# Weight blocks in halves of 1 MB, six row slots for eight, three more kept blocks, and a new order of the work

## The edit

A weight block is loaded in two halves (one packet per partition and half) through two buffers of 1 MB for four of 0.5 MB. The ring has six slots for eight. The room of two slots goes to a third buffer for kept blocks, so that q1 of layer 0, u1 of layer 1 and v of layer 2 are loaded once instead of twice. The durations and the picture of the wire in the scheduler are changed, so the fixed order of the work on every engine, and which rows the vector engine adds itself, come out anew.

```diff
-RING = 8
+RING = 6
-QUARTER = WBLK // 4
-STREAM = 4
+PIECE = WBLK // 2
+STREAM = 2
...
-US = {"quarter": 1.95, "quarter_T": 2.1, ... "gain": 1.8, "score": 1.2, "av": 1.8, "key": 1.0,
...
+US = {"quarter": 1.95, "quarter_T": 2.05, ... "gain": 2.0,
+      "score": 1.1, "av": 1.25, "key": 1.1, "take": 0.62, ... "rope": 2.95,
...
 KEPT = [[(0, "out0"), (1, "c0")],
         [(0, "out1"), (1, "u0"), (2, "q")],
-        [(0, "qkv2"), (0, "q0"), (1, "c1"), (2, "k")],
+        [(0, "q0"), (1, "c1"), (2, "k")],
+        [(0, "qkv2"), (0, "q1"), (1, "u1"), (2, "v")],
         [(0, "qkv0")],
         [(0, "qkv1")]]
...
-def quarters(name):
+def halves(name):
     if name == "ups":
-        return [(0, 768), (768, 768), (1536, 1024)]
-    size = 832 if name == "lat" else QUARTER
-    return [(j * size, size) for j in range(4)]
+        return [(0, 1536), (1536, 1024)]
+    size = 1664 if name == "lat" else PIECE
+    return [(0, size), (size, size)]
...
-    return s, {"bra": "bra1", "brb": "brb1"}.get(name, name), j
+    return s, {"bra": "bra1", "brb": "brb1"}.get(name, name), 2 * j + 1
...
-GB = 423.0
+GB = 421.0
+LOAD = 3.2
...
-    def gathered(at):
-        wire[0] = max(wire[0], at) + 1e3 * 1.0486 / GB
-        return wire[0] + WIRE
-    def transfer(at, mb):
-        own = 1e3 * mb / GB
-        waiting = max(0.0, wire[0] - at)
-        wire[0] = max(wire[0], at) + own
-        return at + own + min(own, waiting) + WIRE
+    def sent(at, queue, mb, what):
+        wire["coming"].append((at, queue, 1e3 * mb / GB, what))
+        wire["coming"].sort(key=lambda x: x[0])
+    def wire_rate():
+        return 0.5 if wire["rows"] and wire["loads"] else 1.0
...
-        wkeep = sb("wkeep", [P, 2, WBLK])
-        wbuf = sb("wbuf", [P, STREAM, QUARTER])
+        wkeep = sb("wkeep", [P, 3, WBLK])
+        wbuf = sb("wbuf", [P, STREAM, PIECE])
...
-                    w = weights(s, name, part)
+                    w = weights(s, name, piece(name, part))
                     cols = 416 if name == "lat" else BLK
                     for i in range(2):
                         k = 2 * part + i
-                        mm = nc.tensor.matmul(bank[:, 0:cols], fT[:, t, k, :], w[:, i * cols:(i + 1) * cols],
+                        mm = nc.tensor.matmul(bank[:, 0:cols], fT[:, t, k, :], w[:, k % 4 * cols:(k % 4 + 1) * cols],
```

More of the change, by code:

```diff
@@ L106, in chunk_heads @@
     return slice(first, first + 2 * hg - 1, 2)
[L112 to L116, removed]
+US = {"quarter": 1.95, "quarter_T": 2.05, "lat_part": 1.6, "small": 0.9, "branch": 0.95, "turn": 0.65, "gain": 2.0,
+      "score": 1.1, "av": 1.25, "key": 1.1, "take": 0.62, "rms": 1.65, "norm": 1.8, "sq": 1.45, "root": 0.35, "rope": 2.95,
+      "soft": 1.85, "end": 1.75, "add": 0.75, "conv": 4.5, "gates": 1.45, "rope2": 5.2, "rope3": 3.5, "lat": 1.0,
+      "branches": 0.75, "topA": (2.65, 2.65, 1.5), "topB": (1.95, 2.2, 1.9), "topC": (1.95, 2.55, 0.7), "gate": 1.05,
+      "y": 2.1, "x": 1.3, "dot": 1.32, "angles": 2.5, "load": 1.28, "hop": 0.06}
 def parts_of(name):
@@ L201, in dense @@
             new = taken(f"qkv{i}", first, *after)
-            sq = put("DVE", "sq", f"qk{i}", US["sq"], new, *[(0, "rope", f"qk{i}", 0)] * s)
+            sq = put("DVE", "sq", f"qk{i}", US["sq"], new, *[(0, "rope", f"qk{i}", 0), (0, "exp", "win_s3", 0)] * s)
             root = put("ACT", "root", f"qk{i}", US["root"], sq, table="sqrt")
@@ L233, in dense @@
             up = taken(n, lat, us=US["small"] * (1 + (n == "uq0")))
-        rope = put("DVE", "rope", "mla", US["rope2"], up)
+        rope = put("DVE", "rope", "mla", US["rope3"], up)
         for n in ("mla_q0", "mla_q1", "mla_k0", "mla_k1"):
@@ L243, in dense @@
             for n in range(2):
-                merged = put("DVE", "branch", f"{e}{n}", US["branches"], both[n])
+                merged = put("DVE", "branch", f"{e}{n}", US["branches"] * (1 + (e == "brb")), both[n])
         turned("mrg0", merged)
@@ L341, in last_use @@
     if name == "ups":
-        return s, "uv" if j == 2 else "uq1", 0
-    return s, {"bra": "bra1", "brb": "brb1"}.get(name, name), j
+        return s, "uv" if j else "uq1", 0
+    return s, {"bra": "bra1", "brb": "brb1"}.get(name, name), 2 * j + 1
 def loads():
@@ L352, in block @@
             what = "kept" if kept_place(layer(s), name) else "w"
-            out.extend((what, s, name, j) for j in range(len(quarters(name))))
+            out.extend((what, s, name, j) for j in range(len(halves(name))))
     for s in range(STEPS):
@@ L393, in before_load, with piece @@
     return last_use(TILES * l, name, j)
[L396 to L400, removed]
+def piece(name, part):
+    return int(name in ("uk", "uv")) if name[0] == "u" and len(name) > 1 and name[1] in "qkv" else part // 2
 def last_part(name):
@@ L445 @@
 WIRE = 2.2
+LOAD = 3.2
 def schedule():
-    done = {("x", 0): 7.0, ("x", 1): 20.0}
+    done = {}
     work, ahead = opening()
@@ L456, in schedule @@
     order = {e: [] for e in ("PE", "ACT", "DVE")}
-    free = dict.fromkeys(("PE", "ACT", "DVE", "POOL", "SP"), 0.0)
+    free = dict.fromkeys(("PE", "ACT", "DVE", "POOL", "SP", "wire"), 0.0)
     rows = {"dots": 0, "gates": 0, "y": [], "adds": [], "X": 0, "gathers": 0, "loads": 0, "finals": 0}
-    table, wire = [None], [0.0]
+    table, wire = [None], {"at": 0.0, "rows": [], "loads": [], "coming": []}
     landed, slot_free, loaded = {}, {}, {}
@@ L463, in schedule, with wire_next, wire_moves @@
     closed = {"acc": {}, "tp": {}, "sc": {}}
-    def gathered(at):
-        wire[0] = max(wire[0], at) + 1e3 * 1.0486 / GB
-        return wire[0] + WIRE
-    def transfer(at, mb):
-        own = 1e3 * mb / GB
-        waiting = max(0.0, wire[0] - at)
-        wire[0] = max(wire[0], at) + own
-        return at + own + min(own, waiting) + WIRE
+    def sent(at, queue, mb, what):
[3 more added lines that the diff above has]
+        return 0.5 if wire["rows"] and wire["loads"] else 1.0
+    def wire_next():
+        ends = [wire["at"] + wire[q][0][0] / wire_rate() for q in ("rows", "loads") if wire[q]]
+        return min(ends + [max(wire["at"], x[0]) for x in wire["coming"][:1]], default=None)
+    def wire_moves(at):
+        rate = wire_rate()
+        for q in ("rows", "loads"):
+            if wire[q]:
+                wire[q][0][0] -= (at - wire["at"]) * rate
+        wire["at"] = at
+        for q in ("rows", "loads"):
+            if wire[q] and wire[q][0][0] < 1e-6:
+                what = wire[q].pop(0)[1]
+                place = landed if q == "rows" else done if what[0] == "x" else loaded
+                place[what] = at + (WIRE if q == "rows" else LOAD)
+                return
+        _, q, us, what = wire["coming"].pop(0)
+        wire[q].append([us, what])
     def bank_opened(key):
@@ L528, in ready @@
                 block = block_of(name)
[L529 to L532, removed]
+                where = loaded_for(s, block), block, piece(name, part)
+                if where not in loaded:
+                    return None
+                at = max(at, loaded[where])
             if kind == "key":
@@ L560, in candidates @@
                     yield max(at) + US["hop"], 0, ("gather", n)
+            return
+        if engine == "wire":
+            if wire_next() is not None:
+                yield wire_next(), -1, None
             return
@@ L605, in run @@
     def run(engine, start, item):
+        if engine == "wire":
+            wire_moves(start)
+            return
         if engine == "POOL":
@@ L609, in run @@
             free["POOL"] = start + 1.3
-            landed[n] = gathered(start + 1.3)
+            sent(start + 1.0, "rows", 1.0486, n)
             return
@@ L614, in run @@
             rows["loads"] += 1
[L615 to L622, removed]
+            free["SP"] = start + 0.45
+            mb = 0.5243 * halves(name)[j][1] / D if what in ("w", "kept") else \
+                {"keys": 0.33, "x": 0.524, "const": 0.7}.get(what, 0.07)
+            sent(start + 0.5, "loads", mb, ("x", s) if what == "x" else ("keys", KEYS.index((s, int(name))))
+                 if what == "keys" else (s, name, j))
             return
@@ L807, in build @@
         qkv_new = [big[:, 0:1280], ring[:, RING - 1, 0:1280]]
-        kept = [caches[:, 1040:1040 + WBLK], wkeep[:, 0, :], wkeep[:, 1, :],
+        kept = [caches[:, 1040:1040 + WBLK], wkeep[:, 0, :], wkeep[:, 1, :], wkeep[:, 2, :],
                 ring[:, 0:2, :].rearrange("p a n -> p (a n)"), ring[:, 2:4, :].rearrange("p a n -> p (a n)")]
@@ L826, in build @@
         w_in = [sem(f"w_in{i}") for i in range(STREAM)]
-        kept_in = [[sem(f"kept_in{i}_{j}") for j in range(4)] for i in range(len(KEPT))]
+        kept_in = [[sem(f"kept_in{i}_{j}") for j in range(2)] for i in range(len(KEPT))]
         k_in = [sem("k_in0"), sem("k_in1")]
@@ L943, in _ @@
                     number = [n for n, _ in W_BLOCKS[layer(s)]].index(name)
-                    first, size = quarters(name)[j]
```

(18 more changed lines are left out.)

## What the kernel has to compute

```python
def peer_ffn_2(h, w_query, sub_keys_1, sub_keys_2, expert_u, expert_v):
    def chunk(xc):                                # 128 tokens
        q = (xc @ w_query).reshape(PEER_TOKEN_CHUNK, PEER_HEADS, 2, PEER_HALF)
        s1 = jnp.einsum('thd,hnd->thn', q[:, :, 0], sub_keys_1).astype(jnp.float32)
        s2 = jnp.einsum('thd,hnd->thn', q[:, :, 1], sub_keys_2).astype(jnp.float32)
        v1, i1 = lax.top_k(s1, PEER_TOPK)
        v2, i2 = lax.top_k(s2, PEER_TOPK)
        ...
        best, pos = lax.top_k(cand, PEER_TOPK)
        idx = jnp.take_along_axis(cand_idx, pos, axis=-1)   # 8 heads x 16
        g = jax.nn.softmax(best, axis=-1)
        u = expert_u[idx]
        act = jax.nn.gelu(jnp.einsum('td,thkd->thk', xc, u).astype(jnp.float32), approximate=False)
        w = (g * act).astype(h.dtype)
        return jnp.einsum('thk,thkd->td', w, expert_v[idx])
    ...

def second_block(...):
    ...
        merged = (jax.nn.sigmoid(gate_a) * (y_a @ w_branch_a[layer])
                  + jax.nn.sigmoid(gate_b) * (y_b @ w_branch_b[layer]))
        x = x + merged @ w_out[layer]
        x = x + peer_ffn_2(rms_norm(x, ffn_norm_g[layer]), w_peer_query[layer], ...)
```

## Baseline

| | before |
|---|---|
| median of 3 runs | 2382.01 us (2380.86 to 2385.78) |
| profiled execution: its time, its span | 2380.57 us, 2378.6 us |
| bytes moved, mean rate | 945.00 MB, 397 GB/s |
| PE, DVE, ACT, POOL busy | 75%, 72%, 38%, 40% |
| granted TensorE clock, mean | 0.92 |
| chain that ended last: DMA, PE, DVE, ACT | 52%, 23%, 13%, 7% |

### Its profile

One profiled execution on the slowest core, in us unless ns is written; L12 is line 12 of the kernel. 1 busy time (PEld: TensorE's weight loads), 2 busy tenths in 40 slices (PEclk: granted clock), 3 DMA queues, 4 the chain that ended last, 5 costly groups with the idle time before them and its releaser, 6 DMA issues.

```text
span 2378.6 us, 20718 instructions
## 1 busy us (share of the span) xinstructions
PE 1772.5 (75%) x6022; PEld 918.7 (39%) x6022; DVE 1722.0 (72%) x3620; ACT 909.5 (38%) x2610; POOL 948.1 (40%) x772
## 2 busy tenths in 40 slices
PE   9887788778775067886877677887667779888776
PEld 5642435326451045642323232642233355222222
DVE  4488888878679987678886486788659768864444
ACT  3244653343133231234442552244256224443333
POOL 0134553235335554333444252254325424444342
PEclk9999889998898589999999879899988989999999
DMA  5599999999999999999999899999989999999997
GB/s 206 177 419 421 422 421 419 417 421 418 417 368 416 422 420 418 416 417 420 421 408 417 319 417 417 397 421 421 417 318 408 419 416 395 421 422 421 422 421 318
DMA packets 151816, 945.00 MB, mean 397 GB/s; under 512 B 17631, under 2 KB 17815, under 8 KB 53399
## 3 DMA queue, kind: packets, MB, share of 16 engines
q0 software_dynamic: 110592, 805.36, 82.1%
q1 hardware_dynamic: 41110, 138.33, 14.9%
HBM read 942.57 MB, written 1.05 MB: 397 GB/s over the span
## 4 chain that ended last, share of the span: by engine, by line
DMA 52%; PE 23%; DVE 13%; ACT 7%; issue 4%; POOL 1%; DVEq 0%; ACTq 0%; SPq 0%; POOLq 0%
DMA ring<-in_uv,idx 39%; DMA wbuf<-in_wts 13%; PE y L1195 10%; DVE ring L1588 5%; PE acc L1077 5%; PE acc L1070 4%; DVE x L1579 4%; POOL ring L981 1%; ACT diag L1369 1%; ACT L1356 1%; ACT wgt L1359 1%; PE y L1077 1%; PE tp L1124 1%; ACT ge L1356 1%; ACT L1316 0%
## 5 line engine op out<-in xcount | busy, mean ns | idle before, releaser
L981 POOL DMA_INDIRECT ring<-in_uv,idx x768 | 947.9, 1234 | 1402.6 <-PE y L1195 923.7
L1195 PE MATMUL y<-ring,diag 128*128 128x512 f32 x2052 | 1056.0, 652 | 399.7 <-ACT diag L1369 388.2
L1588 DVE CUSTOM_DVE_ANT_0 ring<-ring,h 128x1024 f32<-128x1024 f32 x768 | 932.4, 1221 | 372.6 <-DMA ring<-in_uv,idx 371.1
L1195 PEld LDWEIGHTS y<-ring,diag 128*128 128x128 f32 x2052 | 385.3, 203 | 1005.5 <-ACT diag L1369 645.3
L1356 ACT ACTIVATE ge<-a 128x1 f32<-128x1 f32 x768 | 155.1, 202 | 1120.2 <-DVE a L1588 1118.4
L1579 DVE SCALAR_TENSOR_TENSOR x<-ring,wgt,x 128x1024 f32<-128x1024 f32 x255 | 327.1, 1283 | 101.6 <-ACT wgt L1359 91.3
L1070 PE MATMUL acc<-fT,wbuf 128*128 128x128 f32 x1792 | 227.5, 288 | 49.9 <-DMA wbuf<-in_wts 47.6
L1070 PEld LDWEIGHTS acc<-fT,wbuf 128*128 128x128 f32 x1792 | 220.7, 202 | 68.9 <-issue 45.5
L1359 ACT ACTIVATE wgt<-ge,gate 128x1 f32<-128x1 f32 x768 | 226.2, 295 | 25.0
L1077 PE MATMUL acc<-wbuf,fT 128*128 128x512 f32 (+1 forms) x320 | 157.4, 623 | 91.3 <-DMA wbuf<-in_wts 88.5
L1369 ACT ACTIVATE diag<-id_s,wgt 128x128 f32<-128x128 f32 x513 | 205.9, 401 | 16.7
(11 more groups left out here) (163 smaller groups left out, 1194.5 us busy)
## 6 DMA issues: line engine op xcount, KB each, us to landing
wbuf<-in_wts SPq DMA_DIRECT2D x194, 512.0 KB, 12.9
wkeep<-in_wts SPq DMA_DIRECT2D x28, 512.0 KB, 17.0
ring<-in_uv,idx POOLq DMA_INDIRECT x768, 15.3
kbuf<-in_keys SPq DMA_DIRECT2D x22, 256.0 KB, 13.2
ring<-in_wts SPq DMA_DIRECT2D x8, 512.0 KB, 8.5
caches<-in_wts SPq DMA_DIRECT2D x8, 512.0 KB, 14.8
wbuf<-in_wts SPq DMA_DIRECT2D x8, 416.0 KB, 10.5
wbuf<-in_wts SPq DMA_DIRECT2D x4, 384.0 KB, 9.0
```

The source lines that it names most:

```text
L981: nc.gpsimd.indirect_dma_start(ring[:, n % RING, :], None, uv[layer(s)], bass.IndirectOffsetOnAxis(ap=idx[:, tile(s), k:k + 1], axis=0),). ...
L1195: mm = nc.tensor.matmul(y[half][:], diag[:, (d - 1) % DIAGS, :], ring[:, n % RING, D + half * BLK:D + (half + 1) * BLK], start=(k == y_end ...
L1588: ins = v.tensor_tensor_reduce(u, u, h[:, tile(s), :], 1.0, 0.0, ALU.mult, ALU.add, a[:, c:c + 1])
```

## Measured

The edit hardly moved the run time (-0.29%).

The changed kernel takes 2377.01 us (median of 20 executions, 2371.68 to 2382.54) against 2383.41 us of the kernel before (20 executions, 2377.48 to 2390.3). The ratio is 0.9971 with a 95% interval of 0.9961 to 0.998, so it is faster by 0.29%, 6.4 us. The forecast was 20 us.

A forecast was written before the change was run, and what follows sets the result against it. The prediction took the wire (gather and weight queues, 97% of the span) to bound the kernel where the change acts. Its terms, 2382 - 16 - 5 - 6 + 8, gave 2363 us; it predicted 2362 us, range 2335 to 2392.

The forecast's parts named there:

- the sum: Whole kernel: 2382 - 16 - 5 - 6 + 8 = 2363 us, for bytes, longer packets, shorter dense chain and lost slots.
- bytes: Weight queue: three blocks loaded once for both tiles take off 6.3 MB, 16 us at about 390 GB/s.
- The bound: Gather and weight queues, 97% of the span together: bytes taken off are time taken off; compute counts where the wire runs dry.
- The slots: Gather ring: six slots for eight give 17.6 us a turn for 23.4, with 8 us counted lost.
- enough on average: Six slots leave some 9 us in flight, but not enough when vector or tensor engine falls a few gathers behind.
- The halves: Weight queue: doubled packets save perhaps 5 us; a larger wire share shortens the dense chain at seams, 6 us back.
- a chain at 607 us: Dense chain to the next indices: 13.66 us waiting, 2.07 us of products; 2.1 MB of weights at 134 GB/s.
- The way to the other side: Halves freed late, longer dense chains, two slots fewer: five seams idle some 8 us longer, 2405 us; slower had 0.21.

## Afterwards

### Why the prediction was wrong

The change is faster by 6.4 us because three more kept blocks (16.5 us) and a new order of the work (10.7 us) together outweigh the two row slots that paid for the blocks (22.5 us); halves for quarters are worth 1.7 us, no more than the noise. Each figure is the difference of two kernels, each taken against the kernel before on the same chip (2383.4 to 2385.4 us there), one part added at a time and in this sequence:

| added to the kernel before | us against it | this step |
|---|---|---|
| the new order | -10.7 | -10.7 |
| six slots for eight | +11.8 | +22.5 |
| halves for quarters | +10.1 | -1.7 |
| three more kept blocks (all of the change) | -6.4 | -16.5 |

2377.0 us lies in the range of 2335 to 2392 us, but the forecast gain of 20 us is three times what came. That the direction was right was luck: the three parts that the sum priced (bytes, halves, slots) come to 4.3 us slower by this table, and with the old order kept the kernel was 21 us slower. The order, for which the sum had nothing, turned it.

**The bound.** The prediction held that the wire bounds the kernel, so that bytes taken off are time taken off. In the new order this held: the 6.3 MB were put at 16 us, and putting them back into the changed kernel alone cost 16.5 us (10.1 us over the kernel before where the full change is 6.4 under it). In the old order it did not: there the three blocks and the halves together took off only 4.5 us.

**The slots: the term that failed.** I had put 8 us of landing to release against a turn of 17.6 us, found some 9 us of gathers in flight and called that enough on average, with 8 us lost. The average was right: a gather lands after 10.3 or 10.4 us in place of 15.3. The price was not, and this term was mis-sized by nearly three times. With nothing but six slots for eight the kernel took 2410.7 us for 2385.4, 25 us more; in the new order it was 22.5 us. The loss isn't at the seams, where dry stretches were looked for, but in many small gaps away from them: with six slots for eight in the new order 402 GB/s for 421 at 240 to 360 us and 404 for 417 at 1800 to 2000 us. Counted from the packet records of the old order, between 120 and 2340 us, the wire fell short of 421 GB/s by 34 us for 39 in five windows at the seams between steps, 60 to 80 us each, and by 48 us for 17 elsewhere. Some 9 us in flight is little more than three gathers, and what was left to move was 2.2 gathers in the mean for 3.5. Away from the seams it stood under 1.5 gathers for 257 us in place of 84, and the wire lost 32 us for 9 in that time. So the step that failed is "enough on average": a mean of two to three gathers is often nearly none. What made the engines free a slot late at each single gap was not followed.

**The halves: two terms that failed.** I had counted 5 us for longer packets and 6 us for weights that come sooner. Both mechanisms are in the trace. Halves alone moved the same 138.33 MB in 14.3% of the span for 14.9%. Summed over bins of 2 us in which the weight queue moved over 100 GB/s, the packet records give the gathers 265 and the weights 147 GB/s with quarters, and 214 and 204 GB/s with halves: packets of equal size shared the wire nearly evenly. The Trainium skill, in "DMA: Bandwidth & Descriptors", section "Queues, rings and completion order", has each DMA engine go round its queues a packet's worth of descriptors at a time; by that rule longer descriptors carry more bytes a turn, and this trace agrees (weights at 204 GB/s for 147). But halves alone took 2387.1 us for 2385.4, where 11 us less were forecast. The step that failed is that the dense chain waits for weights at the seams, and less with halves, read from a chain at 607 us and carried to every seam. Over the whole kernel the products on streamed weights waited 140 us for them with halves and 136 us with quarters, and ran 19 us longer. At 1320 to 1360 us the weights came 3 us sooner, and then 20 us of one chain on the scalar engine stood between them and the release of the slots in both kernels; the rate at 1320 to 1400 us fell from 343 to 320 GB/s. The Trainium skill, in "DMA: Bandwidth & Descriptors", section "Bandwidth", advises loads of 1 MB or more. Here, where loads of 0.5 MB stood beside the gathers and the wire already moved 411 to 421 GB/s away from the seams, going to 1 MB gave no time (2387.1 us for 2385.4).

**The order: a term that was missing.** The sum had none for it. With the old buffers and the new order alone the kernel took 2374.7 us for 2385.4, which is all of the measured gain and more; with the new buffers and the old order it took 2406.2 us, 27 us more than the changed kernel by the differences from the kernel before. With six slots for eight, and the buffers of before otherwise, the order is worth 13.5 us (11.8 us over the kernel before in place of 25.3). So its worth depends on what stands beside it. The new order fills the dry stretches at 1320 and 1740 us (343 and 306 GB/s become 418 and 418 with the old buffers) and makes two others, where gathers wait 32.6 and 40.1 us for the indices of steps 3 and 5. By the count above the five windows at the seams together lose 37 us for 39 with the old buffers, so the dry stretches moved more than they shrank; with six slots they lose 24 us for 34. Of the 10.7 us the two profiled executions show only 4.1 (spans of 2378.6 and 2374.5 us); the one of before lay 3 us under its median. Which of its moves, more rows for the tensor engine (549 for 513) or the earlier end of the layer seams, earns it was not separated.

**The way to the other side.** It had every seam stand idle some 8 us longer, and gave 2405 us. With the new buffers in the old order the kernel took 2406.2 us, but not by that way: by the same count the five seams together lost 45 us for 39, and the rest 57 us for 17. So the slower outcome was near, its price came from the gaps away from the seams, and the new order kept it off.

**What stays open.** The parts don't simply add. Halves and the three blocks together are worth 18 us in the new order with six slots, but only 4.5 us in the old one (2406.2 for 2410.7). The packet records show where they went in the old order: the wire's loss grew from 82 to 102 us, more than the 15 us that 6.3 MB take at 421 GB/s, and in the new one it stayed at 73 us. Why the old order makes these gaps is open. The waits for the indices of steps 3 and 5 were not taken away by themselves.

### What to carry to other kernels

When buffers are traded for bytes on a full wire, price both. Here the bytes paid at the wire's rate in one order of the work and hardly at all in the other, and two slots less cost nearly three times what the average turn had said. So look at how few transfers stay in flight, how often there is nearly none, and count the gaps where the wire is full today. A chain that waits for a transfer at one seam says nothing of the next seam; read what ends last at each before giving a faster transfer any time. And an order that is made anew beside a change of buffers is a change of its own, to be run alone.

### What the runs showed that I had not expected

Halves lower the granted clock of the tensor engine. In the old order and with eight slots it was 0.894 to 0.904 over the executions with halves against 0.914 to 0.922 of the kernel before; in the new order with six slots 0.923 to 0.930 against 0.930 to 0.943. In the window at 1740 to 1800 us of the old order it is 0.75 for 0.81. The products are the same in count and form. At the first dry stretch four of them took 3.65 us right after a half landed, at a granted clock of 0.54, which is near the lower of the two levels (1.2 and 2.4 GHz), and 1.98 us after a quarter at 1.00. These are the stretch before and the four products, with halves alone and then in the kernel before (length, busy us and instructions of the tensor engine, its weight loads, the vector, the scalar engine and the GpSimd, then clock, DMA share, GB/s):

```profile
1321.00:1329.30 8.30, 3.43 (x9) 1.17 (x8) 3.86 (x5) 5.05 (x10) 1.68 (x1) 1.00 0.82 258
1329.30:1333.00 3.70, 3.70 (x5) 1.70 (x6) 1.00 (x2) 0.00 (x0) 0.00 (x0) 0.54 0.66 258
```

```profile
1320.50:1332.40 11.90, 5.92 (x12) 2.04 (x12) 3.78 (x5) 5.06 (x10) 1.67 (x1) 1.00 0.89 329
1332.40:1334.40 2.00, 1.97 (x5) 1.02 (x6) 1.07 (x2) 0.00 (x0) 0.00 (x0) 1.00 0.78 307
```

The new order raises the clock: with eight slots and quarters it was 0.938 to 0.947, for 0.914 to 0.922 in the old order. Whether the clock by itself makes part of what the halves lack and the order gains was not tried.
